# A two-layer streaming encoder on eight cores: layer 1 in groups of another size and order, weights laid out by partition, a few scalings and loads moved

**Profile.** How to read it: one execution, slowest core, us unless ns; L and a number is a source line. 1 busy time by engine, 2 the same in 40 slices (tenths; PEclk the granted TensorE clock), 3 DMA queues, 4 the chain that set the end, 5 groups by cost and what they waited for, 6 DMA issues and landing times.

```text
span 2013.5 us, 39320 instructions; the slowest of 8 cores (1995.2 to 2013.5 us)
## 1 busy us (share of the span) xinstructions
PE 1595.9 (79%) x13224; PEld 905.8 (45%) x13224; DVE 919.0 (46%) x1891; ACT 901.4 (45%) x1850; POOL 599.4 (30%) x831
## 2 busy tenths in 40 slices
PE   1366877788889877788898846999898998999844
PEld 1243554566666444455666633444343443344321
DVE  0244453545453545545454552253645445354352
ACT  0133433565757443555666631452543435344332
POOL 2144452544443444544434461110111111010000
PEclk7678997999999889999999968999999999999867
DMA  8935117111111111111111035444444545445321
GB/s 124 164 64 75 56 37 150 36 64 36 62 33 64 33 64 45 51 64 33 64 51 46 33 77 122 126 126 134 126 141 132 141 136 148 127 123 156 93 63 54
DMA packets 132942, 174.74 MB, mean 87 GB/s; under 512 B 29326, under 2 KB 106814, under 8 KB 132746
## 3 DMA queue, kind: packets, MB, share of 16 engines
q1 hardware_dynamic: 96794, 115.92, 19.9%
q0 software_dynamic: 35952, 56.32, 13.8%
HBM read 133.48 MB, written 60.79 MB: 96 GB/s over the span
## 4 chain that ended last, share of the span: by engine, by line
PE 51%; DVE 12%; issue 11%; POOL 10%; DMA 7%; ACT 5%; SPq 2%; DVEq 1%; ACTq 0%; POOLq 0%
PE pM L732 6%; PE pS L703 6%; PE pB L570 5%; PE pS L692 5%; PE pA L692 4%; PE pB L692 4%; PE pO L666 3%; PE pB L588 3%; DMA x1n<-x_scr 3%; PE pA L570 3%; PE pA L678 3%; PE pS L645 2%; POOL T L1141 2%; PE pA L588 2%; DVE T L978 2%
## 5 line engine op out<-in xcount | busy, mean ns | idle before, releaser
L570 PE MATMUL pB<-w,xnT 128*128 128x512 bf16 x1040 | 255.8, 390 | 49.3 <-ACT T L786 21.0
L804 ACT ACTIVATE PT<-pS 128x512 bf16<-128x512 f32 (+2 forms) x390 | 213.5, 572 | 67.4 <-PE pS L645 66.8
L678 PE MATMUL pA<-wo,oT 128*128 128x512 bf16 x512 | 143.4, 431 | 86.7 <-DVE T L978 85.6
L732 PE MATMUL pM<-wo,yb 128*128 128x512 bf16 (+1 forms) x528 | 141.4, 416 | 49.7 <-DVE yb L1062 30.0
L570 PEld LDWEIGHTS pB<-w,xnT 128*128 128x128 bf16 x1040 | 98.9, 100 | 154.5 <-issue 65.4
L703 PE MATMUL pS<-U,cw 128*32 128x512 bf16 (+1 forms) x2304 | 137.5, 382 | 23.9 <-ACT ysq L844 14.8
L666 PE MATMUL pO<-VA,PT 128*128 128x130 bf16 x2176 | 149.8, 224 | 1.0 <-DVE T L996 1.0
L666 PEld LDWEIGHTS pO<-VA,PT 128*128 128x128 bf16 x2176 | 139.4, 101 | 5.6 <-issue 1.6
L645 PE MATMUL pS<-qT,KT 128*128 128x256 bf16 x726 | 135.0, 281 | 7.0 <-ACT PT L804 6.8
L804 ACT ACTIVATE PT<-pM 128x512 bf16<-128x512 f32 (+1 forms) x194 | 111.6, 575 | 50.1 <-PE pM L645 49.8
L1231 POOL TENSOR_SCALAR stt<-stt 128x1 f32<-128x1 f32 (+1 forms) x33 | 6.2, 189 | 399.3 <-ACT junk L866 399.3
(11 more groups left out here) (188 smaller groups left out, 3205.0 us busy)
## 6 DMA issues: line engine op xcount, KB each, us to landing
U<-u_scr SPq DMA_DIRECT2D x256, 135.0 KB, 3.0
x_scr<-xg SPq DMA_DIRECT2D x33, 512.0 KB, 2.6
x1n<-x_scr POOLq DMA_DIRECT2D x33, 512.0 KB, 5.2
xg<-x SPq DMA_DIRECT2D x32, 512.0 KB, 4.3
xt<-x_scr POOLq DMA_DIRECT2D x32, 512.0 KB, 5.5
y<-xt SPq DMA_DIRECT2D x32, 512.0 KB, 3.3
ko<-T SPq DMA_DIRECT2D x32, 256.0 KB, 4.7
vo<-T SPq DMA_DIRECT2D x32, 256.0 KB, 4.7
```

What stands on the lines that cost most here:

```text
L570: mm = pe.matmul(bank[b][:, :], xnT[:, dt, :], w0[:, dt, j * 512 : (j + 1) * 512], start=dt == 0, stop=dt == 7)
L678: mm = pe.matmul(bank[b][:, :], oT[:, et, :], wo0[:, et, x * 512 : (x + 1) * 512], start=et == 0, stop=et == 7)
L732: mm = pe.matmul(bank["pM"][0:w, :], yb[:, n % 2, ct, i * 128 : i * 128 + w], wo1[:, ct, j * 512 : (j + 1) * 512], start=ct == 0, stop=ct ...
L804: act.activation(out=PT[:, p % NPT, k, 0:e], in_=bank[b][:, 0:e], func=AF.Exp, scale=0.125).then_inc(out[b], 1)
```

**Timings so far.**

- median of 3 runs: 2013.88 us (2013.82 to 2014.1)
- profiled execution: 2015.03 us; its slowest core's span is 2013.5 us
- other cores' spans: 1995.2 to 2011.3 us, granted clock 0.909 to 0.919
- PE busy: 1595.9 us, 79% of the span
- DVE, ACT, POOL busy: 919.0, 901.4 and 599.4 us
- set-up, to the projections of the second tile: to 105.7 us
- layer 0, to the first projection of layer 1: to 1219.6 us
- layer 1: 1219.6 to 2013.5 us

**Task.**

```python
# layer 0
z = rmsnorm(x, g) @ w_in                       # [T,1024] x [1024,3584]
q, k, v, g_a, u_b, v_b, g_b = split(z)
out_a = rmsnorm(diff_attn(q, k_all, v_all), subln_g) * 0.8 * silu(g_a)   # chunk-causal, T5 bias
out_b = gelu(u_b) * spatial_gate(layernorm(gelu(v_b))) * silu(g_b)
x1 = x + concat(out_a, out_b) @ w_out
# layer 1
a, b, g = split(rmsnorm(x1, g1) @ w_in1)       # [T,1024] x [1024,3072]
u = a * sigmoid(b)
c = depthwise_conv(concat(state, u), width 31) + b_dw
y = rmsnorm(x1 + (silu(layernorm(c)) * silu(g)) @ w_out1, final_g)
```

**Patch.**

1. **Order in layer 0.** The scaling of the input becomes a piece of its own (A0c) behind G4b. G0 moves ahead of OT, and ACT's tanh of G0 waits for the mix of the tile before the last rather than the last (`ob_ready`); DVE's G4b now waits for G0 instead, since both use `T[4]`. The cast to `ZVB` becomes a piece (ZV) behind A0b, so that `xnT` is written ahead of it.
2. **Weights by partition.** `w_in0`, `w_out0`, `w_in1`, `w_out1` and the value cache come from the host in the order in which the partitions hold them, so that a load reads one unbroken run per partition: 4096 elements (6144 for w1a, 2048 for w1b) instead of 8 runs of 512 (768, 256).
3. **Halo and state.** The loads and stores of the convolution's state and zeros leave the set-up for a piece HALO in tile 5's list; W1 moves from tile 5's to tile 6's and waits for them.
4. **Layer 1's groups.** The groups hold [sample, 0], 4, 4, 4, 3, 4, 4, 4, 2, 1 and 1 tiles: eleven instead of nine, 88 steps instead of 72. The first has 144 columns in two segments, so each of its steps stores u twice and reads it eight times.
5. **The way into layer 1.** N1's load is a piece of its own (N1L) on SP's queue, two steps ahead; `cw` is built in eight pieces (CW) between the norms; `wo1` loads behind the last O (WO1) and layer 0's last pieces lie between the first steps of layer 1. P2S stands behind ST.

```diff
+def make_groups():
+    groups, t = [[SAMPLE, position(0)]], 1
+    for size in (4, 4, 4, 3, 4, 4, 4, 2, 1, 1):
+        groups.append([position(k) for k in range(t, t + size)])
+        t += size
+    return groups
...
+def segments(g):
+    if g == 0:
+        return [(2, 0, 0, NSAMPLE), (0, 0, NSAMPLE, 128)]
+    t = prompt_tile(GROUPS[g][0])
+    return [(t // NTILE, t % NTILE * 128, 0, tokens_of(g))]
...
             beside.append(("A0", n + 2, 0))
+        if n + 1 < NT:
+            beside.append(("G0", n + 1, 0))
         if n > 0:
             beside.append(("OT", n - 1, 0))
         beside.extend([("G4", n, 0), ("G4b", n, 0)])
+        if n + 2 < NT:
+            beside.append(("A0c", n + 2, 0))
         if n + 1 < NT:
-            beside.extend([("G2c", n + 1, 0), ("G1b", n + 1, 0), ("G0", n + 1, 0)])
+            beside.extend([("G2c", n + 1, 0), ("G1b", n + 1, 0)])
...
             beside.append(("A0b", n + 2, 0))
+        if n + 1 < NT:
+            beside.append(("ZV", n + 1, 0))
...
         if n == SAMPLE + 1:
+            beside.append(("HALO", 0, 0))
+        if n == SAMPLE + 2:
             beside.append(("W1", 0, 0))
...
-                at.wait_ge(ob_ready, n)
+                at.wait_ge(ob_ready, n if kind == "G3" else max(0, n - 1))
...
                 at.wait_ge(*complete("G4", n, 0))
+                if n + 1 < NT:
+                    at.wait_ge(*copied("G0", n + 1, 0))
...
-            pool.dma_start(out=w0[:, :, j * 512 : (j + 1) * 512], in_=w0v[:, :, j * 512 : (j + 1) * 512]).then_inc(w0_in[j], 16)
+            pool.dma_start(out=w0[:, j, :, :], in_=win0_d.ap()[:, j, :, :]).then_inc(w0_in[j], 16)
...
+            elif kind == "HALO":
+                at.wait_ge(pv_done, 8 * (SAMPLE + 1))
+                sp.dma_start(out=scf[:, :, :], in_=sct_d.ap().rearrange("(c p) t -> p c t", p=128)).then_inc(state_in, 16)
+                sp.dma_start(out=c1s_d.ap()[0:14, :], in_=sc_d.ap()[16:30, :]).then_inc(c1s_kept, 16)
...
+            elif kind == "N1L":
+                k = number_of(n, x)
+                tile = tiles_of(n)[x]
+                projections_done(at)
+                at.wait_ge(x1_kept[tile % 4], x_loads(tile))
+                at.wait_ge(x1_scaled, k - 1 if k > 1 else 0)
+                sp.dma_start(out=x1n[:, k % 2, :], in_=x1_d.ap()[tile]).then_inc(x1_in[k % 2], 16)
```

More of the change, by code:

```diff
@@ L75, in key_slot, with position, offset_of, number_of @@
     return 16 if j == 0 else j - 1
+def position(t):
+    return t if t < SAMPLE else t + 1
+def make_groups():
[4 more added lines that the diff above has]
+    return groups
+GROUPS = make_groups()
+NG = len(GROUPS)
+ENDS = [0, 4, NG - 1]
 def tiles_of(g):
-    if g == NG:
-        return [SAMPLE]
-    return [t if t < SAMPLE else t + 1 for t in range(4 * g, 4 * g + 4)]
+    return GROUPS[g]
+def offset_of(g, i):
+    return sum(width_of(n) for n in GROUPS[g][:i])
 def tokens_of(g):
-    return NSAMPLE if g == NG else 512
+    return offset_of(g, len(GROUPS[g]))
+def number_of(g, i):
+    return sum(len(x) for x in GROUPS[:g]) + i
+def segments(g):
[3 more added lines that the diff above has]
+    return [(t // NTILE, t % NTILE * 128, 0, tokens_of(g))]
+def segments_upto(s):
+    return sum(len(segments(k // 8)) for k in range(s % 2, s + 1, 2))
 def ends_sequence(g):
-    return g in (3, 7, NG)
+    return g in ENDS
+def kept_rows(g):
+    return NSAMPLE if g == 0 else 30
 def work_order():
     out = [("X", n, 0) for n in range(3)]
-    out.extend([("A0", 0, 0), ("A0b", 0, 0), ("A0", 1, 0)])
-    out.extend((k, 0, 0) for k in ("K", "V", "SETB", "Q", "G2", "SETN", "G2b", "G1", "SETW", "G2c", "SETC", "G0", "G1b", "G2d", "G3"))
+    out.extend([("A0", 0, 0), ("A0c", 0, 0), ("A0b", 0, 0), ("A0", 1, 0), ("A0c", 1, 0)])
+    out.extend((k, 0, 0) for k in ("K", "V", "SETB", "Q", "G2", "SETN", "G2b", "G1", "SETW", "G2c", "SETC", "G0", "G1b", "G2d", "G3", "ZV"))
     out.append(("A0b", 1, 0))
@@ L164, in work_order @@
     }
-    steps = [(g, c) for g in range(NG + 1) for c in range(8)]
+    steps = [(g, c) for g in range(NG) for c in range(8)]
     for s in range(len(steps) + 18):
@@ L189, in work_order @@
         half = (len(norms) + 1) // 2
-        if 0 < s < len(steps):
+        if s < len(steps):
             out.extend([("PB", g, c), ("PA", g, c)])
+        out.extend(closing.get(s, []))
         out.extend(norms[:half])
@@ L207, in work_order @@
             out.append(("ST", *steps[s - 3]))
+            if steps[s - 3][1] == 7:
+                out.append(("P2S", steps[s - 3][0], 0))
         while tails:
@@ L549, in layer0_done @@
         at.wait_ge(gv_kept, 16)
+    tile_at = [(g, i) for g in range(NG) for i in range(len(tiles_of(g)))]
     def step_of(g, c):
@@ L874, in vector_program @@
             kind, n, x = piece
-            if kind == "A0":
+            if kind == "A0c":
                 at.wait_ge(rstd, n + 1)
@@ L1320, in sync_program @@
+                for q, t0, _, w in segments(n):
+                    for j in range(4):
+                        sp.dma_start(
+                            out=U4[32 * j : 32 * j + 32, s % 2, :, first : first + w + 28],
+                            in_=bass.AP(u_d, (q * D + x * 128) * PITCH + t0 + 1 + j, [[PITCH, 32], [32 * PITCH, 4], [1, w + 28]]),
+                        ).then_inc(u4_in[s % 2], 16)
+                    first += w + 28
             elif kind == "TF":
-                k = 4 * n + x
+                k = number_of(n, x)
```

202 lines of the change are left out of this document (99 added, 103 removed), and 1 row of the table late.

**After the run.** Run time went down by 3.2%.

The changed kernel took 1954.1 us (median of four runs) where the kernel before took 2013.99 on the same chip: a ratio of 0.9684 (95% interval 0.966 to 0.9709), some 63 us less. The forecast was 1942. One of the four runs (2065.97 us) had one die at a lower granted clock and is left out of the ratio, which goes by the means of the others (1949.21 to 1954.42), while the median counts it. The profiled execution took 1953.77 us, with a span of 1952.2 on its slowest core (core 7, from which rows of after come).

The account below looks back on a forecast made before the run. Small layer 0 tiles were held bound by a loop through PE, ACT, POOL and DVE, full layer 1 groups by PE's columns; -66 + 13 + 10 + 5 - 16 + 12 - 12 - 18 = -72 us gave 1942, range 1888 to 1992.

Parts of the forecast that it names:

- Loop (-66): Layer 0's tiles: small tiles take 27.4 us instead of 30.9, large ones save 1.2 each; -66 us.
- the picture of O: Layer 0's loop: PE's O waits less for G4b once the scaling stands behind it; idle under 30 us, from 85.6.
- The first rival: Layer 0: G4b waits for G0 as long as for the scaling; 16 us gained instead of 66, 1992; chance 20%.
- Set-up (+13): Start: the second tile's input lands behind the large weight packets, near 82 us instead of 55.9; +13 us.
- The second rival: Weight loads: large packets do not hold up the small ones on the other queue; 1894 us; chance 20%.
- W1 (+10): Layer 0's tile with W1's loads: its stores and load land only when the 12 KB runs are done; +10 us.
- HALO (+5): Tile 5: a load of 1024 short runs, DVE's wait for it and four stores on SP hold up others; +5 us.
- The value cache (0): Layer 0's cache load: its runs still end in pieces of 128 elements, so no change; 0 us.
- Last tile (-16): Way into layer 1: loads go ahead on SP and norms between pieces of `cw` end near 1202 us; -16 us.
- First group (+12): Layer 1's opening: eight steps of 5.9 us and wo1's packets make it 58 us, 32 of them idle; +12 us.
- Body (-12): Layer 1's wide groups: P2S behind ST ends most of PE's 22.2 us for SG, x1's loads come earlier; -12 us.
- End (-18): Layer 1's end: a last group of 128 columns cuts 70 us after the last projection to 40; -18 us net.

Follow-up runs that it names:

- the order alone: The kernel before with only layer 0's new order (scaling behind G4b, G0 ahead of OT, cast behind A0b); ratio 0.9657 to the kernel before.
- the cast alone: The kernel before with only the cast to `ZVB` as a piece of its own behind A0b; ratio 0.9844 to the kernel before.
- the experiment on the runs of `w_in0`: The changed kernel with `w_in0` and `w_out0` read again in eight runs of 512 elements per partition; ratio 0.96 to the kernel before.

**Why the prediction was right, and where it was not.**

The sum was -72 and the spans gave -61 (2005.4 to 1944.4). That they lie so near is in part luck, as errors of both signs meet in it: from K to K came 8 us more than was said (59.2 against 66 - 10 - 5), in the last tile 7 less and in layer 1 13 less. By its steps:

- **Loop (-66): right in kind, 11 us short.** 76.8 with the order alone. Small tiles take 27.1 us (forecast 27.4). Wrong was the picture of O: its idle was to fall under 30 us and stands at 70.9, because G0's tanh took the scaling's place ahead of `oT`. The first rival named this very mechanism and gave 1992 for it; the wait came, but the loop does not hang on O, whose wait is the same 86.7 with the cast alone. What shortens it besides `xnT` is not shown; that G0's product no longer stands between G2c and G2d, as the order has it, is argued only.
- **Set-up (+13): right in size and cause, by luck in its working.** 11.7, input at 79.65, and the experiment on the runs of `w_in0` shows that they do it. The second rival falls. But a turn (one packet of either queue on an engine) with 8 KB took 16 us x 16 engines / 317 = 0.81 us, not 0.96, as 317 of the 361 packets were of 8 KB, and the weights were through near 69 us, not 82. The input was as late nevertheless, since SP could not issue it until 57 us; that SP's issues would be held up was not in the working.
- **W1 (+10): right.** Its tile took 51.9 us; over a small tile of the same kernel that is 24.7, against 12.1 before (43.1 over 31). Of the 12.6, 8.2 are the runs; the rest fits a load that stayed as long while the loop got shorter.
- **HALO (+5): too small, 8.8,** and curable by loading a tile ahead. The value cache (0) was not tried by itself; the tile with its load took 34.0 us, with the order alone 33.7.
- **Last tile (-16): too large, -9.3.** The first load of x1 took 8.38 us beside w1b's instead of the 4.00 of the earlier trace rows; that may be 4.4 of the 6.7 missing. And the new order by itself made this stretch longer, 101.3 instead of 97.7, so against it the way into layer 1 gave 12.9. It was not tried by itself.
- **First group (+12): its length was right** (59.8 us, forecast 58), its halt nearly (a step of 16.4 among steps of 7, so 9.4; forecast 10 to 15).
- **Body (-12): too small.** P2S alone gives 26.8. I took half of the idle row, and left out the lower clock behind each halt.
- **End (-18): the term that failed.** Layer 1 gave 4.8 us in all, where the three terms said 18. With 26.8 from P2S, all else in it cost 22, if the two simply add up, where first group, end and x1's loads were to give 6 or more. The split into 2, 1, 1 costs 23 of this against one wide group. I priced the narrow steps by their own columns and issues, 4.2 us each; the eight of the first group of 128 took 6.9, with the products of the groups before them inside. Only in the last one, which has little to take over, a step took 4.5, 31.7 us for seven. The drain itself came near what was said: 45.8 us from the last projection to the end (forecast 40), where it was 70.

**What to carry over.**

Where two queues share the engines, long runs on the one cost whoever waits for small packets on the other: lay out by partition what is itself waited for while nobody waits beside it (here the weights came 21 us sooner and nobody needed them), and keep the runs short, or issue the awaited load first, where somebody does. A narrow last group saves the drain only if its steps don't inherit the tails of the wide ones; count in every step what earlier groups still owe. And a load is moved by what it waits for, not by its place in the list of an engine that has nothing else to do; look at what it will stand beside at the new place, for a halt may only move.

**What was not expected of the hardware.**

- An issue of SP, 0.43 us when free, mostly took 5 to 9 us while large packets ran beside its queue: the small loads held up the instruction stream, stores included, and not only themselves. The four issues of the lambdas took 5.6 to 6.1 us each in after, and 0.5 to 1.9 with the short runs of `w_in0`.
- A halt of PE of 2.06 us cost more than itself: behind it eight products of 1.73 us took 3.02, at a granted clock of 0.75.
